# Relative bias as a VectorE product after the exponential from the fourth chunk on, and four buffer sets for the first projections

## The diff under test

From chunk 3 on (`EB0 = 3`) the score matmuls of the diagonal groups are no longer followed by a matmul of the identity with `BT`. `BT` is replaced in place by its exponential, once, before attention of chunk 3, and VectorE multiplies the bf16 exponentials by it after ScalarE has written them: four multiplications for each chunk and head, of 128 x 128, 128 x 512 (two tiles at once), 128 x 128 and 128 x 256 elements.

In chunk 0 the norm of q and k uses four sets of buffers laid over the not yet used `kg` and `vg` tiles, instead of two; k and v are projected alternately and q last; the small tables `tabx`, `Gs` and `wrow` move from the `uT` tiles to `kg4` and `kg5`; the table `mtab` is loaded by the sync queue ahead of the qkv weights; the load of `hk` stands ahead of the front end instead of behind its second step.

```diff
+        f0 = [(AR.at(kg0 + 2 * K * i, [512], F32), AR.at(kg0 + (12 + 2 * i) * K, [512], BF16), AR.at(kg0 + (13 + 2 * i) * K, [16], F32))
+              for i in range(4)]
...
-        AR.reset(u0)
-        tabx = AR.alloc([NH], F32)
-        Gs = AR.alloc([384], F32)
-        wrow = AR.alloc([384], BF16)
-        for i in range(16):
-            P.alias['uT%d' % i] = ['tabx', 'Gs', 'wrow']
+        Gs = AR.at(kg0 + 8 * K, [384], F32)
+        tabx = AR.at(kg0 + 8 * K + 1536, [NH], F32)
+        wrow = AR.at(kg0 + 10 * K, [384], BF16)
+        P.alias['kg4'] = ['tabx', 'Gs', 'wrow']
+        P.alias['kg5'] = ['tabx', 'Gs', 'wrow']
...
+        dma('sync', mtab, cm_d.rearrange("p (a b c) -> p a b c", a=2, b=16, c=16), 'c0d', [], ['mtab'])
         for j in range(3):
             load_stage(j)
...
-        dma('gpsimd', mtab, cm_d.rearrange("p (a b c) -> p a b c", a=2, b=16, c=16), 'c0d', [], ['mtab'])
...
-        dma('gpsimd', scr_k[:, 64:80, :], cE_d, 'c4', ['wrow'], ['kE'])
+        dma('gpsimd', scr_k[:, 64:80, :], cE_d, 'c4', [], ['kE'])
+        dma('gpsimd', hk, bass.AP(scr_w.tensor, 0, [[1, 128], [384, 8], [1, 256]]), 'c3', ['scr_w'], ['PT0', 'PT1'])
...
-        def fnormT(bk):
-            i = fctr[0] % 2
+        def fnormT(c, bk):
+            i = fctr[0] % (2 if c else 4)
             fctr[0] += 1
-            sk, qk_k, ss = 'nsq%d' % i, 'qk%d' % i, 'ss%d' % i
+            if c:
+                sk, qk_k, ss = 'nsq%d' % i, 'qk%d' % i, 'ss%d' % i
+                sqb, qkb, ssb = nsq[i], qk[i], ssqk[:, i, :]
+            else:
+                sk, qk_k, ss = 'kg%d' % i, 'vg%d' % i, 'vg%d' % i
+                sqb, qkb, ssb = f0[i]
...
-            return [((2.7, 2.4, 1.8)[j], lambda j=j, tl=tl: go(j, tl)) for j in (1, 0, 2) for tl in range(TPC)]
+            return [((2.7, 2.4, 1.8)[j], lambda j=j, tl=tl: go(j, tl)) for j, tl in ([(j, tl) for tl in range(TPC) for j in (1, 2)] + [(0, tl) for tl in range(TPC)] if c == 0 else [(j, tl) for j in (1, 0, 2) for tl in range(TPC)])]
...
+        EB0 = 3
...
-                   lhsT=kg[sl[t // 8]][0:80, (t % 8) * 128:(t % 8 + 1) * 128], rhs=qb[qs][0:80, q0:CH], start=fst, stop=(bias is None), skip_group_check=True)
-                if bias is not None:
+                   lhsT=kg[sl[t // 8]][0:80, (t % 8) * 128:(t % 8 + 1) * 128], rhs=qb[qs][0:80, q0:CH], start=fst, stop=(bias is None or c >= EB0), skip_group_check=True)
+                if bias is not None and c < EB0:
                     bc, bw, b0 = bias
                     op('tensor', 'matmul', ['BT', 'identb'], ['B%d' % bk], out=bankf[bk][:, bc:bc + bw], lhsT=identb,
                        rhs=BT[:, h, b0:b0 + bw], start=False, stop=True, skip_group_check=True)
...
+            if c < EB0:
+                return
+            if len(g) == 3:
+                v = pt.rearrange("p (a b) -> p a b", a=2, b=512)[:, :, 0:256]
+                op('vector', 'tensor_tensor', [ptk, 'BT'], [ptk], out=v, in0=v, in1=BT[:, h, :].unsqueeze(1).to_broadcast([128, 2, 256]), op=ALU.mult)
+            for (t, i_, col, q0, bias) in (g[2:] if len(g) == 3 else g):
+                if bias is not None:
+                    bc, bw, b0 = bias
+                    v = pt[:, i_ * 512 + bc:i_ * 512 + bc + bw]
+                    op('vector', 'tensor_tensor', [ptk, 'BT'], [ptk], out=v, in0=v, in1=BT[:, h, b0:b0 + bw], op=ALU.mult)
...
-                dma('gpsimd', hk, bass.AP(scr_w.tensor, 0, [[1, 128], [384, 8], [1, 256]]), 'c3', ['scr_w'], ['PT0', 'PT1'])
...
+        op('scalar', 'activation', ['BT'], ['BT'], out=BT.rearrange("p a b -> p (a b)"), in_=BT.rearrange("p a b -> p (a b)"), func=AF.Exp)
```

More of the change, by code:

```diff
@@ L799, in fproj @@
             return bk
-        def fnormT(bk):
-            i = fctr[0] % 2
+        def fnormT(c, bk):
+            i = fctr[0] % (2 if c else 4)
             fctr[0] += 1
-            sk, qk_k, ss = 'nsq%d' % i, 'qk%d' % i, 'ss%d' % i
[L805 to L810, removed]
+            if c:
[4 more added lines that the diff above has]
+                sqb, qkb, ssb = f0[i]
+            op('scalar', 'activation', ['B%d' % bk], [sk], out=sqb, in_=bankf[bk], func=AF.Square)
+            op('vector', 'tensor_reduce', [sk], [ss], out=ssb[:, 0:8], in_=sqb.rearrange("p (a b) -> p a b", a=8, b=64), axis=AX.X, op=ALU.add)
+            op('scalar', 'activation', [ss], [ss], out=ssb[:, 8:16], in_=ssb[:, 0:8], func=AF.Ln, scale=1.0 / DH, bias=EPS)
+            op('scalar', 'activation', [ss], [ss], out=ssb[:, 0:8], in_=ssb[:, 8:16], func=AF.Exp, scale=-0.5)
+            op('vector', 'tensor_tensor', ['B%d' % bk, ss], [qk_k], out=qkb.rearrange("p (a b) -> p a b", a=8, b=64),
+               in0=bankf[bk].rearrange("p (a b) -> p a b", a=8, b=64), in1=ssb[:, 0:8].unsqueeze(2).to_broadcast([128, 8, 64]), op=ALU.mult)
@@ L811, in fnormT @@
             bt = gb()
             for pr in range(4):
-                op('tensor', 'transpose', [qk_k, 'identb'], ['B%d' % bt], out=bankb[bt][:, pr * 128:(pr + 1) * 128], in_=qk[i][:, pr * 128:(pr + 1) * 128], identity=identb)
+                op('tensor', 'transpose', [qk_k, 'identb'], ['B%d' % bt], out=bankb[bt][:, pr * 128:(pr + 1) * 128], in_=qkb[:, pr * 128:(pr + 1) * 128], identity=identb)
             return bt
         def FE_k(c, tl):
-            bt = fnormT(fproj(c, tl, 'qkv1'))
+            bt = fnormT(c, fproj(c, tl, 'qkv1'))
@@ L831, in FE_q @@
             b = 2 * c + tl // 2
-            bt = fnormT(fproj(c, tl, 'qkv0'))
+            bt = fnormT(c, fproj(c, tl, 'qkv0'))
             sl = slice(tl * 128, (tl + 1) * 128)
```

## What the kernel has to compute

```python
# SEQ 4096, D_MODEL 1024, N_HEADS 8, HEAD_DIM 64, BLOCK 256, TOPK 3, D_FF 4096; one batch element a core
q, k = rmsnorm(q, q_norm_w), rmsnorm(k, k_norm_w)            # per head
gate = einsum(q, mean of k over each fully past block)        # the top 3 blocks are kept
s_sel = einsum(q, k_sel) * scale + bias_tab[h, bucket(q_pos - k_pos_sel)]
s_own = einsum(q, k_own) * scale + bias_tab[h, bucket(q_pos - k_pos_own)]
s_own = where(q_pos >= k_pos_own, s_own, -inf)
p = softmax(concatenate([s_sel, s_own]))
o_attn = p_sel @ v_sel + p_own @ v_own
o_rnn  = RG_LRU(conv1d(x_rnn)) * gelu(y_rnn)
merged = sigmoid(g_attn) * (o_attn @ w_proj_attn) + sigmoid(g_rnn) * (o_rnn @ w_proj_rnn)
x = x + merged @ w_out
x = x + square(relu(rmsnorm(x) @ w_ff1)) @ w_ff2
```

## The kernel as it stood

| what | value |
|---|---|
| median of 3 runs | 2612.43 us (2611.44 to 2614.76) |
| profiled execution's own time | 2607.91 us |
| its span, slowest core (core 3) | 2606.2 us |
| spans of the eight cores | 2584.6 to 2606.2 us |
| mean granted TensorE clock, die 0 and die 1 | 0.968, 0.969 |
| TensorE busy | 2406.1 us (92%) |
| VectorE busy | 1134.1 us (44%) |
| ScalarE busy | 1587.8 us (61%) |
| GpSimd busy | 467.2 us (18%) |
| the chain that ended last | TensorE 81%, DMA 11%, ScalarE 3%, VectorE 2% |

### Profiler output for the unedited kernel

How to read it: one execution, slowest core, us unless ns; L and a number is a source line. 1 busy time by engine, 2 the same in 40 slices (tenths; PEclk the granted TensorE clock), 3 DMA queues, 4 the chain that set the end, 5 groups by cost and what they waited for, 6 DMA issues and landing times.

```text
span 2606.2 us, 38637 instructions; the slowest of 8 cores (2584.6 to 2606.2 us)
## 1 busy us (share of the span) xinstructions
PE 2406.1 (92%) x11366; PEld 1086.1 (42%) x11366; DVE 1134.1 (44%) x2006; ACT 1587.8 (61%) x2309; POOL 467.2 (18%) x360
## 2 busy tenths in 40 slices
PE   4577689899899999999999999999999999999989
PEld 1233344344344444444444444444444444444434
DVE  4566343445536344444436344343325432533331
ACT  2587675557755677647665567676657664766330
POOL 2121102012121113111121112122112111211210
PEclk9788899999999999999999999999999999999999
DMA  8989999977865656655565655644664465445544
GB/s 215 199 170 174 140 256 201 248 240 230 271 228 197 213 176 219 206 180 183 167 219 180 210 188 184 222 149 152 207 199 151 164 200 190 161 133 167 201 150 138
DMA packets 169610, 500.13 MB, mean 192 GB/s; under 512 B 19661, under 2 KB 74469, under 8 KB 141232
## 3 DMA queue, kind: packets, MB, share of 16 engines
q1 hardware_dynamic: 144976, 473.53, 57.8%
q0 software_dynamic: 24432, 24.13, 7.5%
HBM read 445.42 MB, written 97.52 MB: 208 GB/s over the span
## 4 chain that ended last, share of the span: by engine, by line
PE 81%; DMA 11%; ACT 3%; issue 2%; DVE 2%; POOL 1%; SPq 1%; DVEq 0%; ACTq 0%; POOLq 0%
PE bank L539 81%; ACT arena L539 3%; DMA arena<-scr_v 2%; DMA arena<-scr_q 2%; DVE arena L539 2%; DMA img_rnn<-w_rnn 2%; DMA scr_q<-arena 1%; DMA arena<-scr_k 1%; DMA arena<-xT 1%; DMA arena<-w 1%; DMA scr_v<-arena 1%; ACT L539 1%; SPq L545 0%; POOL arena L539 0%; DMA arena<-scr_h 0%
## 5 line engine op out<-in xcount | busy, mean ns | idle before, releaser
L539 PE MATMUL bank<-arena 128*128 128x512 bf16 (+6 forms) x11366 | 2406.1, 372 | 196.8 <-DVE arena L539 84.4
L539 PEld LDWEIGHTS bank<-arena 128*128 128x128 bf16 (+2 forms) x11366 | 1086.1, 99 | 1516.3 <-issue 371.1
L539 ACT ACTIVATE arena<-bank 128x1024 bf16<-128x1024 f32 (+3 forms) x1040 | 794.7, 792 | 493.0 <-PE bank L539 464.5
L539 POOL TENSOR_TENSOR arena<-arena 128x512 bf16<-128x512 f32 (+1 forms) x253 | 312.2, 1235 | 1439.9 <-ACT arena L539 769.4
L539 ACT ACTIVATE arena<-arena 128x512 f32<-128x512 f32 (+2 forms) x722 | 416.8, 599 | 120.1 <-DVE arena L539 92.4
L539 DVE TENSOR_TENSOR arena<-arena 128x512 bf16<-128x512 f32 (+3 forms) x359 | 234.9, 666 | 275.2 <-ACT arena L539 259.8
L539 DVE SCALAR_TENSOR_TENSOR arena<-arena 128x512 f32<-128x512 f32 (+2 forms) x385 | 279.7, 752 | 133.1 <-ACT arena L539 122.7
L539 DVE TENSOR_TENSOR arena<-bank,arena 128x512 bf16<-128x512 f32 (+3 forms) x218 | 138.2, 638 | 426.3 <-PE bank L539 325.8
L539 DVE SCALAR_TENSOR_TENSOR arena<-arena,bank 128x512 f32<-128x512 f32 x256 | 175.1, 685 | 332.2 <-PE bank L539 231.0
L539 ACT ACTIVATE arena<-bank,arena 128x512 f32<-128x512 f32 x256 | 170.3, 687 | 160.5 <-PE bank L539 130.5
L539 POOL TENSOR_SCALAR arena<-arena 128x512 f32<-128x512 f32 x64 | 124.3, 1943 | 505.8 <-ACT arena L539 490.2
(11 more groups left out here) (25 smaller groups left out, 69.9 us busy)
## 6 DMA issues: line engine op xcount, KB each, us to landing
arena<-img SPq DMA_DIRECT2D x120, 1024.0 KB, 5.9
arena<-img_gat SPq DMA_DIRECT2D x64, 896.0 KB, 6.2
arena<-img_rnn SPq DMA_DIRECT2D x32, 1024.0 KB, 6.1
arena<-scr_v SPq DMA_DIRECT2D x128, 256.0 KB, 5.8
arena<-xT SPq DMA_DIRECT2D x15, 2048.0 KB, 10.0
arena<-scr_k SPq DMA_DIRECT2D x128, 160.0 KB, 5.4
arena<-img_o SPq DMA_DIRECT2D x16, 1024.0 KB, 5.5
arena<-w SPq DMA_DIRECT2D x32, 512.0 KB, 7.8
```

Source lines behind the costliest of these rows:

```text
L539: return getattr(e, meth)(**a_)
```

## Expected

The prediction took TensorE as the bound where the bias changes. Columns 17 us, plus 1 for weight loads, minus 3 for waits, plus 3 from the start: 18 us gained, 2612.4 to 2594 us, range 2577 to 2611 us.

## Timing with the edit

New time over old: 0.9957, so close to no change.

The changed kernel took 2601.23 us (median of 6 executions), the kernel before 2611.93 us (median of 6). The ratio is 0.9957, with a 95% interval from 0.9944 to 0.997: faster by 11.2 us (7.8 to 14.6 us). Executions in which one die ran at a lower clock, one of the changed kernel's six among them, are left out of every ratio in this document.

What follows compares the result with a forecast made beforehand.

Steps and rivals of the forecast that it cites:

- its charge: Attention from the fourth chunk on: 3 us charged for TensorE waiting on VectorE products between exponential and values matmul.
- TensorE is the bound, so its columns come off almost one for one: Attention from the fourth chunk on: removing 40960 columns of identity matmuls from busy TensorE saves 17 us.
- 1 us for weight loads: Removed identity matmuls: short ones may cost more than their columns through weight loads, up to 4 us; 1 us counted.
- 58 us of products on VectorE, off the path; 3 us of waits: Attention from the fourth chunk on: 160 multiplications take 58 us of free VectorE time, delaying TensorE only 3 us.
- the way to the other side: Products queue behind VectorE, 24 us of TensorE waits; q's later store costs 8 us: 2626 us; slower by over 0.2%: 0.11.
- The start: 3 us, between 12 gained and 10 lost: Kernel start: four buffer sets may shorten idle TensorE time, but q is projected last; 3 us gain counted.
- one chain: Kernel start: 39.93 us cast of weights, then q's store and load, 19.58 and 14.16 us; argued against a large gain.

## Afterwards

### Why the prediction was right in its direction and too large

**The main cause of the measured gain is the changed start, not the bias.** The start alone (four buffer sets, q last, the small tables moved, loads earlier, all identity matmuls kept) gave 0.9941 (0.9906 to 0.9976) of the time before, 15 us. The bias part alone (products for identity matmuls from the fourth chunk on) gave 0.9983 (0.9962 to 1.0005), 4 us. The whole change gave 0.9957 (0.9944 to 0.997), 11 us. The prediction, 2594 us with a gain of 18 us, had it the other way round: 15 us from the bias, after its charge, and 3 us from the start. The measured 2601.23 us lies within its range, and that is in part luck: two errors of its sum, of opposite sign and some 11 us each, stand behind it.

**"TensorE is the bound, so its columns come off almost one for one": 17 us, and 1 us for weight loads.** The bound was read rightly; the rate was too high. With every queue in its old order and the 200 matmuls simply left out, the stretch from the first to the seventh chunk written fell from 1693.4 to 1684.3 us in the mean of the cores, 9.1 us of 13.2 us of columns; the same edit on the kernel with the new start gave 9.9 us (1691.9 to 1682.0 us). TensorE's idle time grew by 1.7 us and its overhead beyond columns by 2.0 us. No extra gain from weight loads was seen. In the changed kernel, with its new order, the same stretch fell by 5.3 us only (1693.4 to 1688.1 us).

**The step that failed most: nothing in the sum for the order of the work.** The kernel's scheduler ordered all queues anew, and put attention's last step later against the rest: between attention's last matmul and the matmul that needs its stored and loaded result TensorE's queue has 20 matmuls instead of 40, and the load left 12.7 us after the seventh chunk was written instead of 8.4 us (core 3). TensorE then waited 3.4 us for it and went on at half clock: over 20 us its granted clock was 0.74 against 1.00. The stretch behind the seventh chunk took 202.0 us instead of 194.2 us, 7.8 us in the mean. With the same matmuls gone and the old order of that stretch it stays at 194.2 us, and with the changed order and no products it takes 201.3 us, so the products are not the reason. The new order costs a little further up too: 1688.1 us from the first to the seventh chunk, where the old order without the matmuls took 1684.3 us. What the bias part gained in the middle, 5.3 us, the last stretch took back. For the whole time, with matmuls and products both left out, the order of the changed kernel gave 0.9947 (0.9926 to 0.9968) of the time before, and the order found with the matmuls still in 0.9904 (0.9886 to 0.9922), 11 us apart with the same work (the second on another chip, each against the kernel before on its own).

**"58 us of products on VectorE, off the path; 3 us of waits."** Their size was near: 52.8 us (252, 351 and 464 ns for 128, 256 and 512 elements). Their cost on the path does not stand clear of the noise: without them, the order kept, the ratio to before is 0.9947 (0.9926 to 0.9968), with them 0.9957 (0.9944 to 0.997), and no stretch moved by more than 2.2 us. The 24 us of the way to the other side, TensorE waiting at each product, did not occur.

**"The start: 3 us, between 12 gained and 10 lost."** It gave 15 us (6 to 25 us). The prediction looked at the buffer sets and at q's later place; these alone gave 1.0005 (0.9987 to 1.0022). It passed over the moved tables. They had kept the second chunk's x from loading: both early loads of x were issued by 28 us instead of by 55 us, and the second chunk's q was stored at about 133 us instead of 169 us. The tables and loads alone gave 0.9977 (0.9961 to 0.9994), 6 us, so the moved tables are a part of the gain and not shown to be all of it. The prediction argued for little from one chain, through the load of weights into `img_rnn` and q's store and load. Waiting for q did indeed not become less: up to 800 us, TensorE waited for it (engine, what it waited for, us in total, times, longest), in the kernel before and then in the changed one:

```profile
PE bank L539 <- DMA arena<-scr_q: 21.9, 3, 14.1
PE bank L539 <- DMA arena<-scr_q: 21.4, 1, 21.4
```

But that chain was one of several. From 330 to 850 us TensorE waited for other loads in the kernel before, among them:

```profile
PE bank L539 <- DMA arena<-scr_k: 4.9, 2, 3.7
PE bank L539 <- DMA arena<-scr_v: 2.2, 2, 2.0
PE bank L539 <- DMA arena<-scr_h: 2.1, 1, 2.1
```

and the only wait for a DMA in the changed one (its slowest core, 1, against core 3 before) is

```profile
PE bank L539 <- DMA arena<-img_rnn: 0.4, 1, 0.4
```

In the mean of the cores these waits for loads fell from 5.9 to 1.2 us, and to 3.3 us with the new start alone. In the kernel before they lie on four cores: 9.1 to 11.9 us on cores 1, 3, 4 and 6, and 0 to 2.2 us on the others.

**What stays open.** The pieces do not add up: 15 and 4 us apart, 11 us together. The intervals allow it to be noise; the long last stretch, over 200 us in all three kernels whose queues the scheduler ordered with the bias part in, is not. And the mean core gained less in the profiles than the slowest one, on which the metric goes (2595.2 to 2591.6 us against 2606.2 to 2597.8 us). The cores come together in the start: in the kernel before cores 1, 3, 4 and 6, the four slowest at the end, have attention of the third chunk stored at 445.9 to 451.2 us and the others at 430.2 to 435.4 us; in the changed kernel all eight have it at 418.7 to 431.2 us. Why half of the cores were late was not tested.

### What to carry to other kernels

Where a scheduler orders the queues, a change to the work is also a change of order: measure the work with the order kept (strike the operations after scheduling), and then the order by itself, or 8 us lost at the far end of the kernel are put down to the operation that was edited. Count what shares memory with an early load: a small table can hold back the load that the second stage starts from. Look at the last stretch, where a store and its load have little other work behind them, before counting on a gain further up.

### What the runs showed of the hardware

A short wait costs more than itself. Behind 3.4 us of waiting for a load, and waits of 0.9 and 1.8 us after it, the same four matmuls of 512 columns took 1.86 us where they had taken 1.02 us, and the stretch lost 3.1 us to half clock on top of 3.9 us of further idle time (means of the cores, behind the load of attention's result). The Trainium skill, in "TensorE: Matmul & The Clock Gate", section "What's actually happening", has two levels, 1.2 GHz when idle and 2.4 GHz when busy; the trace agrees, with these two durations and a granted clock of 0.50 from 2415 to 2420 us on core 3 of the changed kernel. The 0.81 that cores 0 and 1 of the kernel with the bias part alone were granted near the end is neither of the two.

A product of bf16 tiles of 512 elements took 464 ns on VectorE, one with f32 inputs of the same size 720 ns. The Trainium skill, in "VectorE: DVE Perf Modes", section "The perf-mode tier table (the rule you actually need)", lets a product of two bf16 tiles in on-chip memory run at twice the rate of f32. The trace agrees for the part that grows with the elements: from 128 to 512 elements the median went from 224 to 426 ns in bf16 and from 285 to 686 ns in f32 (core 1 of the changed kernel), 0.53 against 1.05 ns an element, with some 150 ns fixed in both, so that at 512 elements the means keep a ratio of 0.64. The broadcast of the bias over two tiles did not prevent it.
